# Quarters of the merged halves, norms by the tile, the first `u` earlier, and 52 expert tiles ahead of the gates

## Chip, cores and metric

The kernel runs on one core of one Trainium2 chip. The metric is the device time of one execution in microseconds (us); less is better. The time before is the median of three runs.

## What is computed

One layer of a hybrid encoder block on 512 tokens of width 1024, all in float32. Cut to what the change touches:

```
xn = rmsnorm(x) ;  proj = xn @ w_in                     # queries, keys, values, gates
merged = g0*(y_sb @ w_sb_o) + g1*(y_ml @ w_ml_o) + g2*(y_mem @ w_mem_o)   # g: sigmoid gates
h  = x + merged @ w_out
hn = rmsnorm(h)
qry = hn @ w_peer_q                                     # 8 heads x 2 halves x 128
v1,i1 / v2,i2 = top16 of each half against 128 keys ; top_v, top_c = top16 of the 256 sums
gates = softmax(top_v) ; idx = e1*128 + e2
out = h + sum over the chosen experts of gates * gelu(u[idx] . hn) * v[idx]
```

The experts are computed densely: activations of all 16384 experts for all tokens, in 128 tiles of 128 experts, multiplied by a gate matrix that is zero but at the chosen ones.

## The kernel before, in words

The program is written by hand, one list of instructions for each engine, tied together by counting semaphores; each engine works its list strictly in order. Float32 products are made of a high and a low part of both operands (three matmuls for the projections, two for the experts).

*Items.* All projection weights come as 102 items of 128 x 1024: `load_item` (SP) fills one of four raw buffers, `high_w` (ACT, L962) makes the high part, `low_ws` (POOL, L377) the low part, and PE takes it in `t_item` (L565, result transposed) or `n_item` (L576), 24 matmuls each. `item_done` counts finished items; `high_w(n)` waits until item n-2 is done, since there are two buffers for the pair.

*Start.* SP loads four tiles of `x`, then `mem`, `cols`, `bif` and four weight items (L420). ACT squares four tiles (L954), takes one square root for all four (L955), does the same for `mem`, and makes two weight parts. DVE scales the four tiles of `x` (L1219), then `mem` (L1223). PE turns 4 x 8 blocks (L597), ACT and DVE make the high and low part of `xT` (L973, L1229), and the projection begins.

*Branches.* `branch(b)` on PE makes four items for each of three branches; ACT makes the sigmoid of a gate pair (L1091); DVE multiplies two banks with it (L1436, counted in `br_used`) and adds both to `mergedT` (L1441, counted in `gated`). After all 24 additions ACT copies `mergedT` in four quarters to a high part (L1096), DVE subtracts to make the low part (L1444), and PE begins the output projection (items 78 to 85), after a wait for `gated` 24 and for the first quarter.

*`h`.* DVE adds `x` to the four banks of either half (L1451). Then ACT: four squares (L1103), one root (L1104); DVE: four scalings (L1455); PE: 32 turns after the last scaling (L821); ACT and DVE: high and low part of `hT` (L1109, L1461). Ahead of the squares ACT's list has `high_w` of items 80 to 87 (L1097).

*Queries and experts.* 16 query items with the key scores (`key_scores`, L826), whose copies (`score_copy`) feed DVE's first top-16 lists. DVE then makes second lists for four token tiles one after another (`second_lists`, `winners`, `finish_lists`, `take_lists`, L1555 on). PE meanwhile does N_TOP = 48 expert tiles (`up`, 16 matmuls each); after tiles 20, 30, 40 and 46 (TURN_AFTER) it turns the list of one token tile, waiting for it (`list_ready`). Low parts of these tiles are POOL's (L415), of all later ones DVE's (L1589). Then come 64 gate groups, each of 16 small matmuls on one-hot matrices (L904) between three quarters of an `up` tile, then the remaining tiles, then 128 `down` tiles (L876).

```
N_TOP, PER_BLOCK = 48, 12
EXP_AFTER, TURN_AFTER = (10, 20, 30, 40), (20, 30, 40, 46)
```

Of the kernel before, what the change touches and what calls it, by code (L numbers as in the profile page):

```python
# [59 lines left out]
N_TOP, PER_BLOCK = 48, 12  # L60
# [13 lines left out]
EXP_AFTER, TURN_AFTER = (10, 20, 30, 40), (20, 30, 40, 46)  # L74
# [12 lines left out]
def build(nc, A, out, gates_dram, pre_dram, acts_dram):  # L87
    ctx = ExitStack()
    with ctx:
# [198 lines left out]
        proj_out, n_out, pq_out, h_out = sem("proj_out"), sem("n_out"), sem("pq_out"), sem("h_out")  # L288
# [130 lines left out]
        def _(sp):  # L419
            for i in range(TT):  # L420
                sp.dma_start(xs3[:, i, :], A["x"][i * P:(i + 1) * P, :]).then_inc(x_in[i], 16)
            sp.dma_start(mems3, A["mem"].rearrange("(t p) d -> p t d", p=P)).then_inc(mem_in, 16)
            sp.dma_start(cols[:, :], A["cols"]).then_inc(params_in, 16)
            sp.dma_start(bif[:, :], A["bif"]).then_inc(params_in, 16)
# [133 lines left out]
        def _(pe):  # L558
# [35 lines left out]
            pe.wait_ge(scaled, TT)  # L594
            for k in range(KD):
                for i in range(TT):
                    ins = turn(bank(k)[:, i * P:(i + 1) * P], xs3[:, i, k * P:(k + 1) * P])  # L597
                ins.then_inc(turned, 1)
# [215 lines left out]
            pe.wait_ge(gated, 24)  # L814
            for b in range(2):
                for j in range(4):
                    n = I_OUT + 4 * b + j
                    n_item(n, n % 2, j, 4 * b, gr4, TT, landed=m_lo if b == 0 else None)


            pe.wait_ge(h_normed, 1)  # L821
            for k in range(KD):
                for i in range(TT):
                    ins = turn(bank(k)[:, i * P:(i + 1) * P], hs3[:, i, k * P:(k + 1) * P])
                ins.then_inc(hT_done, 1)
# [116 lines left out]
        def _(act):  # L942
# [9 lines left out]
            for i in range(TT):  # L952
                act.wait_ge(x_in[i], 16)
                link(act.activation(work[:, 0:D], xs3[:, i, :], ACT.Square, accum_out=sums[:, i:i + 1]))  # L954
            act.activation(roots[:, S_X:TT], sums[:, S_X:TT], ACT.Sqrt, bias=eps_col[:, :],  # L955
                           scale=1.0 / D).then_inc(rooted, 1)
            act.wait_ge(mem_in, 16)
            for i in range(MT):
                link(act.activation(work[:, 0:D], mems3[:, i, :], ACT.Square, accum_out=sums[:, TT + i:TT + i + 1]))
            act.activation(roots[:, TT:S_Q], sums[:, TT:S_Q], ACT.Sqrt, bias=eps_col[:, :],  # L960
                           scale=1.0 / D).then_inc(rooted, 1)
# [14 lines left out]
            for n in range(4):  # L976
                act.wait_ge(item_done, n + 1)
                act.activation(projT3[:, n, :], bank(n), ACT.Copy, scale=SBD ** -0.5).then_inc(proj_out, 1)
                high_w(n + 2, (n + 2) % 4)
            with act.Fori(1, I_IF // 4) as i:  # L980
# [107 lines left out]
            with act.Fori(0, 3) as b:  # L1088
                for i in range(4):
                    act.wait_ge(pre_back[i], b * 16 + 16)  # L1090
                    act.activation(gate_s3[:, i, :], gate_s3[:, i, :], ACT.Sigmoid).then_inc(sig_done, 1)  # L1091
                    high_w(b * 4 + (I_BR + i + 2), (I_BR + i + 2) % 4)

            act.wait_ge(gated, 24)
            for q in range(4):
                act.activation(merged_r[:, q * D:(q + 1) * D], mergedT[:, q * D:(q + 1) * D], ACT.Copy).then_inc(m_hi, 1)  # L1096
# [3 lines left out]

            for t in range(TT):
                act.wait_ge(h_out, TT + t + 1)
                link(act.activation(junk, h3[:, t, :], ACT.Square, accum_out=sums[:, S_H + t:S_H + t + 1]))  # L1103
            act.activation(roots[:, S_H:S_H + TT], sums[:, S_H:S_H + TT], ACT.Sqrt, bias=eps_col[:, :],  # L1104
                           scale=1.0 / D).then_inc(h_rooted, 1)
# [9 lines left out]

            def queries(i, last=False):
# [587 lines left out]
```

## Time and profile before

| | us |
|---|---|
| median of 3 runs | 1784.99 (1778.95 to 1785.67) |
| the profiled execution | 1784.44 |
| its span, first to last instruction | 1782.7 |
| PE busy (matmuls) | 1705.3 |
| DVE busy | 1064.6 |
| ACT busy | 763.1 |
| POOL busy | 414.1 |
| mean granted TensorE clock | 0.981 |

The profile is of one execution. "Busy" sums an engine's instructions; matmuls overlap, so a busy PE can still run at half clock. In rows of waits the engine that waited stands left of the arrow, what ended its wait right of it. A granted clock of 1.00 is 2.4 GHz, 0.50 is 1.2 GHz.

### The profile page before, as it was taken

What the parts mean: (1) busy time and instruction counts of PE and PEld (TensorE: products, weight loads), DVE (VectorE), ACT (ScalarE), POOL (GpSimd) and SP (SyncE); (2) the same over time, 40 slices, a digit from 0 to 9 for tenths busy, and PEclk for the clock granted to TensorE, in tenths of its full rate; (3) what the DMA queues carried; (4) which work ended last, traced back from release to release, by engine and by line L of the source; (5) the groups of instructions that cost most, each with busy time, mean ns of one, the idle gap of its engine ahead of it and who ended that gap; (6) DMA issues with size and microseconds to landing.
All of it is one profiled execution on the core that took longest, in us unless ns stands there. A gap on an engine that the chain in (4) does not pass through costs nothing.

```text
span 1782.7 us, 23924 instructions
## 1 busy us (share of the span) xinstructions
PE 1705.3 (96%) x8228; PEld 1379.4 (77%) x8228; DVE 1064.6 (60%) x1860; ACT 763.1 (43%) x924; POOL 414.1 (23%) x246
## 2 busy tenths in 40 slices
PE   6999979998989879999989999999999999999998
PEld 5888757776768668878877888888878888888886
DVE  3116332113468337899998888863366666666664
ACT  5232254441354243345445555554444444444442
POOL 3444533332234323378760000000000000000000
PEclk9999989999999889999999999999999999999999
DMA  4222312221235222156656888876789988888883
GB/s 178 95 94 95 118 65 89 72 89 53 72 141 202 81 83 83 71 187 214 213 177 229 294 289 297 300 293 238 270 290 301 289 293 286 285 290 289 289 289 129
DMA packets 164265, 343.83 MB, mean 193 GB/s; under 512 B 11496, under 2 KB 77032, under 8 KB 162024
## 3 DMA queue, kind: packets, MB, share of 16 engines
q1 hardware_dynamic: 164200, 342.98, 55.7%
q8 instruction: 39, 0.64, 0.2%
q14 instruction: 26, 0.21, 0.0%
HBM read 267.43 MB, written 75.50 MB: 192 GB/s over the span
## 4 chain that ended last, share of the span: by engine, by line
PE 73%; issue 12%; DVE 8%; POOL 5%; ACT 1%; DMA 1%; DVEq 0%; POOLq 0%; SPq 0%; ACTq 0%
PE ps L876 26%; PE ps L867 19%; PE ps L572 12%; POOL w_r L377 5%; PE ps L904 3%; PE ps L806 3%; PE ps L585 3%; PE ps L673 2%; PE ps L682 1%; DMA uraw<-in_u 1%; PE ps L664 1%; DVE picks L1535 1%; PE ps L831 1%; PE ps L718 1%; DVE top_small L1538 1%
## 5 line engine op out<-in xcount | busy, mean ns | idle before, releaser
L876 PE MATMUL ps<-v_r,w_pairs 128*128 128x512 f32 x2048 | 466.0, 390 | 3.2 <-DVE w_pairs L1621 3.2
L876 PEld LDWEIGHTS ps<-v_r,w_pairs 128*128 128x128 f32 x2048 | 385.4, 188 | 83.7 <-DVE v_r L1618 3.6
L867 PE MATMUL ps<-hT_r,u_r 128*128 128x512 f32 x1024 | 409.6, 400 | 5.5 <-POOL u_r L415 3.2
L867 PE MATMUL ps<-x_two,u_r 128*128 128x512 f32 x1024 | 402.7, 393 | 0.0
L377 POOL TENSOR_TENSOR w_r<-w_raw,w_r 128x1024 fp32r<-128x1024 f32 x102 | 248.5, 2437 | 322.2 <-ACT w_r L966 322.2
L1190 ACT ACTIVATE v_r<-vraw 128x1024 fp32r<-128x1024 f32 x128 | 135.7, 1060 | 252.1 <-PE ps L876 248.0
L1618 DVE TENSOR_TENSOR v_r<-vraw,v_r 128x1024 fp32r<-128x1024 f32 x128 | 156.9, 1226 | 145.2 <-ACT v_r L1190 145.2
L572 PE MATMUL ps<-xT_r,w_r 128*128 128x512 f32 x1008 | 238.9, 396 | 0.8 <-DVE pre_stage L1320 0.8
L867 PEld LDWEIGHTS ps<-hT_r,u_r 128*128 128x128 f32 x1024 | 194.7, 190 | 45.8 <-issue 6.1
L867 PEld LDWEIGHTS ps<-x_two,u_r 128*128 128x128 f32 x1024 | 194.8, 190 | 38.8
L572 PEld LDWEIGHTS ps<-xT_r,w_r 128*128 128x128 f32 x1008 | 189.4, 190 | 42.4 <-issue 1.4
L966 ACT ACTIVATE w_r<-w_raw 128x1024 fp32r<-128x1024 f32 x102 | 107.7, 1056 | 240.3 <-PE ps L585 113.8
L1141 ACT ACTIVATE act_stage<-ps 128x512 f32<-128x512 f32 x128 | 76.5, 598 | 192.8 <-PE ps L867 190.4
L1589 DVE TENSOR_TENSOR u_r<-uraw,u_r 128x1024 fp32r<-128x1024 f32 x80 | 97.8, 1223 | 96.5 <-ACT u_r L1133 94.1
L415 POOL TENSOR_TENSOR u_r<-uraw,u_r 128x1024 fp32r<-128x1024 f32 x48 | 138.2, 2891 | 53.2 <-ACT u_r L1133 53.0
L1133 ACT ACTIVATE u_r<-uraw 128x1024 fp32r<-128x1024 f32 x128 | 134.7, 1053 | 16.5 <-DMA uraw<-in_u 16.5
L1320 DVE TENSOR_SCALAR pre_stage<-ps,cols 128x512 f32<-128x512 f32 x24 | 18.0, 750 | 139.3 <-PE ps L572 139.3
L1163 ACT ACTIVATE stage<-ps 128x1024 f32<-128x1024 f32 x64 | 65.5, 1024 | 60.9 <-PE ps L904 60.9
L572 PE MATMUL ps<-hT_r,w_r 128*128 128x512 f32 x384 | 91.0, 393 | 0.0
L1614 DVE TENSOR_TENSOR w_f<-act_in,g_in 128x512 f32<-128x512 f32 x128 | 87.6, 684 | 4.3 <-issue 2.3
L1621 DVE SCALAR_TENSOR_TENSOR w_pairs<-w_pairs,w_f 128x512 fp32r<-128x512 f32 x128 | 87.5, 684 | 0.0
L585 PE MATMUL ps<-w_r,xT_r 128*128 128x512 f32 x384 | 87.2, 389 | 0.0
(218 smaller groups left out, 1802.5 us busy)
## 6 DMA issues: line engine op xcount, KB each, us to landing
uraw<-in_u SPq DMA_DIRECT2D x128, 512.0 KB, 3.6
vraw<-in_v SPq DMA_DIRECT2D x128, 512.0 KB, 5.3
w_raw<-in_w SPq DMA_DIRECT2D x102, 512.0 KB, 3.3
acts_out<-act_stage SPq DMA_DIRECT2D x128, 256.0 KB, 2.2
gates<-stage SPq DMA_DIRECT2D x16, 2048.0 KB, 7.4
g_in<-gates SPq DMA_DIRECT2D x32, 1024.0 KB, 8.2
act_in<-acts_out SPq DMA_DIRECT2D x128, 256.0 KB, 5.2
gates_pre<-pre_stage SPq DMA_DIRECT2D x24, 256.0 KB, 2.2
```

What stands on the lines that cost most here:

```text
L377: pool.tensor_tensor(wr4[:, n % 2, 1, :], raw3[:, n % 4, :], wr4[:, n % 2, 0, :].bitcast(F32), ALU.subtract).then_inc(w_lo_ready, 1)
L415: pool.tensor_tensor(u2[n % 4][:, 1, :], u_raw[n % 4], u2[n % 4][:, 0, :].bitcast(F32), ALU.subtract).then_inc(u_lo, 1)
L572: ins = pe.matmul(bank(b), wr4[:, s, ww, k * P:(k + 1) * P], act[:, wa, k, :], start=k == 0 and ww + wa == 0, stop=k == KD - 1 and ww == 1)
L585: ins = pe.matmul(bank(b0 + t), act[:, wa, 2 * j + k, t * P:(t + 1) * P], wr4[:, s, ww, k * BANK:(k + 1) * BANK], start=j == 0 and k == 0 ...
L867: ins = pe.matmul(bank(s % 2), u2[s][:, w, k * P:(k + 1) * P], x2[:, k, :] if w else hr4[:, 0, k, :], start=i == 0, stop=i == 15, skip_gro ...
L876: ins = pe.matmul(bank(2 * q + h), w2[:, s, w, q * P:(q + 1) * P], v2[s][:, w, h * BANK:(h + 1) * BANK], start=start and w == 0, stop=stop ...
L966: act.activation(wr4[:, q % 2, 0, :], raw3[:, q, :], ACT.Copy).then_inc(w_hi_ready, 1)
L1133: act.activation(u2[s][:, 0, :], u_raw[s], ACT.Copy, scale=KEEP).then_inc(u_hi, 1)
L1190: act.activation(v2[s][:, 0, :], vr[:, s, :], ACT.Copy, scale=KEEP).then_inc(v_hi, 1)
L1589: dve.tensor_tensor(u2[s][:, 1, :], u_raw[s], u2[s][:, 0, :].bitcast(F32), ALU.subtract).then_inc(u_lo_dve, 1)
L1614: dve.tensor_tensor(wf[:, s % 2, :].rearrange("p (b t) -> p b t", t=BLK), ai3[:, s, :].rearrange("p (b t) -> p b t", t=BLK), g4[:, par, :, ...
L1618: dve.tensor_tensor(v2[s][:, 1, :], vr[:, s, :], v2[s][:, 0, :].bitcast(F32), ALU.subtract).then_inc(v_lo, 1)
```

## The change

- Constants: 52 expert tiles ahead of the gates instead of 48, exponentials after tiles 10, 20, 31, 42 and turns after 20, 31, 42, 49. 28 tiles instead of 32 are left behind the gates.
- Start: SP loads the first weight item ahead of `cols`, and `mem` behind four weight items. ACT asks for a square root of a constant first, then squares tile 0, and each tile has its own root; tile 1 is squared on DVE. DVE scales each tile as its root comes; PE turns each tile as it is scaled. `mem` is squared on ACT behind item 0, scaled on DVE behind the low parts of `xT`.
- Merge: the third branch is written out of the loop. ACT copies quarter q, and DVE subtracts it, one item behind its additions. PE waits for `br_used` 24 instead of `gated` 24.
- Output projection: the last item goes token tile by token tile, with a signal (`out_tile`) behind each.
- `h`: root and scaling by the tile, a root of a constant ahead of the squares, PE turns blocks 0 to 3 of a tile as it is scaled and blocks 4 to 7 of all tiles behind that.
- The high part of `u` tile 0 is made behind the copy of query item 100.

```diff
-N_TOP, PER_BLOCK = 48, 12
+N_TOP, PER_BLOCK = 52, 12
-EXP_AFTER, TURN_AFTER = (10, 20, 30, 40), (20, 30, 40, 46)
+EXP_AFTER, TURN_AFTER = (10, 20, 31, 42), (20, 31, 42, 49)
...
# SP
-            sp.dma_start(mems3, A["mem"].rearrange("(t p) d -> p t d", p=P)).then_inc(mem_in, 16)
+            load_item(0, 0)
             sp.dma_start(cols[:, :], A["cols"]).then_inc(params_in, 16)
             sp.dma_start(bif[:, :], A["bif"]).then_inc(params_in, 16)
-            for s in range(4):
+            for s in range(1, 4):
                 load_item(s, s)
+            sp.dma_start(mems3, A["mem"].rearrange("(t p) d -> p t d", p=P)).then_inc(mem_in, 16)
...
# PE
-            pe.wait_ge(gated, 24)
+            pe.wait_ge(br_used, 24)
...
+            take_item(I_PQ - 1)
+            for t in range(TT):
+                for k in (6, 7):
+                    for ww, wa in PARTS:
+                        ins = pe.matmul(bank(4 + t), gr4[:, wa, k, t * P:(t + 1) * P],
...
+                ins.then_inc(item_done if t == TT - 1 else out_tile, 1)
-            pe.wait_ge(h_normed, 1)
-            for k in range(KD):
-                for i in range(TT):
+            for t in range(TT):
+                pe.wait_ge(h_normed, t + 1)
+                for k in range(4):
+                    ins = turn(bank(k)[:, t * P:(t + 1) * P], hs3[:, t, k * P:(k + 1) * P])
...
+            pe.wait_ge(h_out, 2 * TT)
+            for k in range(4, KD):
+                for t in range(TT):
...
# ACT
+            act.activation(roots[:, 60:61], eps_col[:, :], ACT.Sqrt)
+            square_x(0)
+            root_x(0)
+            act.wait_ge(squared, 1)
+            root_x(1)
+            for i in range(2, TT):
+                square_x(i)
+                root_x(i)
...
+            def merged_hi(q):
+                act.wait_ge(gated, 18 + 2 * q)
+                act.activation(merged_r[:, q * D:(q + 1) * D], mergedT[:, q * D:(q + 1) * D], ACT.Copy).then_inc(m_hi, 1)
+            for i in range(4):
+                gate_of(2, i)
+                if i >= 1:
+                    merged_hi(i - 1)
+            merged_hi(3)
             for n in range(I_OUT + 2, I_PQ + 2):
                 high_w(n, n % 4)
+            link(act.activation(roots[:, 60:61], eps_col[:, :], ACT.Sqrt))
             for t in range(TT):
+                c_ = slice(S_H + t, S_H + t + 1)
                 act.wait_ge(h_out, TT + t + 1)
+                link(act.activation(junk, h3[:, t, :], ACT.Square, accum_out=sums[:, c_]))
+                act.activation(roots[:, c_], sums[:, c_], ACT.Sqrt, bias=eps_col[:, :],
+                               scale=1.0 / D).then_inc(h_rooted, 1)
...
+                    if last and s == 2:
+                        high_u(0, 0)
...
# DVE
+            for i in range(4):
+                gate_branch(2, i)
+                if i >= 1:
+                    merged_lo(i - 1)
+            merged_lo(3)
...
+            for t in range(TT):
+                if t < TT - 1:
+                    dve.wait_ge(out_tile, t + 1)
+                else:
+                    dve.wait_ge(item_done, I_OUT + 8)
+                add_x(1, t)
+                if t >= 1:
+                    norm_h(t - 1)
+            norm_h(TT - 1)
```

How instructions stand now, at the two places where order decides. First ACT from the last weight copies of the output projection to the parts of `hT`. Before:

```order
L966 ACTIVATE w_r<-w_raw 128x1024 [waits item_done,w_in3]
L1103 ACTIVATE junk,sums<-h_res 128x1024 [waits h_out]
L1103 ACTIVATE junk,sums<-h_res 128x1024 [waits h_out,act_step] x3
L1104 ACT_TABLE_LOAD
L1104 ACTIVATE roots<-sums,eps_col 128x4 [waits act_step]
L1109 ACTIVATE hT_r<-ps,cols 128x512 [waits hT_done] x8
```

Now:

```order
L1001 ACTIVATE w_r<-w_raw 128x1024 [waits item_done,w_in3]
L1147 ACT_TABLE_LOAD
L1147 ACTIVATE roots<-eps_col 128x1
L1151 ACTIVATE junk,sums<-h_res 128x1024 [waits h_out,act_step]
L1152 ACTIVATE roots<-sums,eps_col 128x1 [waits act_step]
L1151 ACTIVATE junk,sums<-h_res 128x1024 [waits h_out]
L1152 ACTIVATE roots<-sums,eps_col 128x1 [waits act_step]
```

The weight copy at the top is item 87's in both; it waits for the whole output projection, and all squares stay behind it. The table load moved from behind the squares to ahead of them.

Then DVE over the same stretch. Before:

```order
L1451 TENSOR_TENSOR h_res<-ps,x_again 128x512 [waits item_done]
L1451 TENSOR_TENSOR h_res<-ps,x_again 128x512 x3
L1453 RECIPROCAL rstd<-roots 128x4 [waits h_rooted]
L1455 TENSOR_SCALAR h_scaled<-h_res,rstd 128x1024 [waits dve_step]
L1455 TENSOR_SCALAR h_scaled<-h_res,rstd 128x1024 x3
```

Now:

```order
L1512 TENSOR_TENSOR h_res<-ps,x_again 128x512 [waits out_tile] x2
L1518 RECIPROCAL rstd<-roots 128x1 [waits h_rooted]
L1519 TENSOR_SCALAR h_scaled<-h_res,rstd 128x1024 [waits dve_step]
L1512 TENSOR_TENSOR h_res<-ps,x_again 128x512 [waits out_tile]
L1518 RECIPROCAL rstd<-roots 128x1 [waits h_rooted]
L1519 TENSOR_SCALAR h_scaled<-h_res,rstd 128x1024 [waits dve_step]
L1512 TENSOR_TENSOR h_res<-ps,x_again 128x512 [waits item_done]
```

The sums of tiles 2 and 3 now each stand behind a reciprocal that waits for ACT's root of an earlier tile.

## Rows read from the trace of the kernel before

**Rows 1.** The page: busy us (share) xinstructions.
```profile
PE 1705.3 (96%) x8228; PEld 1379.4 (77%) x8228; DVE 1064.6 (60%) x1860; ACT 763.1 (43%) x924; POOL 414.1 (23%) x246
```
**Rows 2.** Waits, whole program: who waited for whom: us, times, longest.
```profile
PE ps L560 <- DVE xs L1219: 14.9, 1, 14.9
...
PE ps L560 <- DVE h_scaled L1455: 10.4, 1, 10.4
...
PE ps L585 <- DVE merged_r L1444: 7.2, 1, 7.2
...
PE ps L560 <- DVE top_small L1543: 5.1, 1, 5.1
```
**Rows 3.** Waits of PE, 760 to 1310.
```profile
PE ps L867 <- POOL u_r L415: 3.2, 1, 3.2
...
PE ps L904 <- DVE onehots L1585: 1.2, 1, 1.2
```
**Rows 4.** Timeline of the start: start, us, engine, line, tile [idle before].
```profile
8.99 1.06 ACT L954 ACTIVATE work<-xs 128x1024 f32<-128x1024 f32 x1
...
10.15 1.28 ACT L955 ACT_TABLE_LOAD   x1
...
11.99 2.74 DVE L1219 TENSOR_SCALAR xs<-xs,rstd 128x1024 f32<-128x1024 f32 x4
...
14.88 5.00 PE L560 MATMUL ps<-ident,xs 128*128 128x128 f32 x32 [14.88 <-DVE xs L1219]
15.32 5.28 POOL L377 TENSOR_TENSOR w_r<-w_raw,w_r 128x1024 fp32r<-128x1024 f32 x2 [11.82 <-ACT w_r L966]
...
18.35 5.34 DVE L1229 SCALAR_TENSOR_TENSOR xT_r<-ps,cols,xT_r 128x512 fp32r<-128x512 f32 x8
...
25.38 0.60 ACT L978 ACTIVATE projT<-ps 128x512 f32<-128x512 f32 x1 [4.10 <-PE ps L572]
```
**Rows 5.** The tile `xs`: time of its four loads from issue to landing.
```profile
DMA to landing us min/median/max: 3.3/5.0/6.6
```
**Rows 6.** Timeline of branches and merge.
```profile
528.90 56.32 PE L806 MATMUL ps<-y_r,w_r 128*128 128x512 f32 x240 [2.34 <-POOL w_r L377]
...
585.34 1.29 DVE L1436 TENSOR_TENSOR gate_s<-ps,gate_s 128x512 f32<-128x512 f32 x2 [0.78 <-PE ps L806]
...
586.55 3.39 DVE L1441 TENSOR_TENSOR mergedT<-mergedT,gate_s 128x512 f32<-128x512 f32 x2
...
591.06 4.63 DVE L1444 TENSOR_TENSOR merged_r<-mergedT,merged_r 128x1024 fp32r<-128x1024 f32 x4 [1.12 <-ACT merged_r L1096]
...
600.77 1.06 ACT L966 ACTIVATE w_r<-w_raw 128x1024 fp32r<-128x1024 f32 x1 [6.91 <-PE ps L585]
```
**Rows 7.** The chain that ended last, 583 to 660: start, us, what.
```profile
592.43 46.34 PE ps L585 x192
...
638.85 1.06 ACT w_r L966
...
649.14 5.32 PE ps L560 x32
```
**Rows 8.** Timeline behind the output projection.
```profile
638.79 2.48 DVE L1451 TENSOR_TENSOR h_res<-ps,x_again 128x512 f32<-128x512 f32 x4 [19.21 <-PE ps L585]
```
**Rows 9.** Windows: stretch, us, PE, PEld, DVE, ACT, POOL busy, PEclk, DMA share, GB/s.
```profile
652.00:653.00 1.00, 1.00 (x9) 1.00 (x8) 0.90 (x2) 0.94 (x2) 0.00 (x0) 0.76 0.00 0
```
**Rows 10.** The chain, expert tiles ahead of and behind the gates.
```profile
759.28 79.15 PE ps L867 x336
...
917.65 23.97 PE ps L867 x96
...
1186.08 93.73 PE ps L867 x412
```
**Rows 11.** Timeline of DVE where it takes the first turned list.
```profile
838.87 0.42 DVE L1550 CAST e_rows<-ps 128x256 bf16<-128x256 f32 x1 [3.13 <-PE ps L560]
```
**Rows 12.** Windows, the gates stage.
```profile
960.00:1186.00 226.00, 225.33 (x1678) 182.78 (x1677) 200.35 (x282) 128.40 (x150) 0.00 (x0) 1.00 0.82 295
```

More of the change, by code:

```diff
@@ L429, in load_item @@
                 sp.dma_start(raw3[:, s, :], A["w"][n]).then_inc(w_in[s], 16)
-            for s in range(4):
+            load_item(0, 0)
+            sp.dma_start(cols[:, :], A["cols"]).then_inc(params_in, 16)
+            sp.dma_start(bif[:, :], A["bif"]).then_inc(params_in, 16)
+            for s in range(1, 4):
                 load_item(s, s)
+            sp.dma_start(mems3, A["mem"].rearrange("(t p) d -> p t d", p=P)).then_inc(mem_in, 16)
             with sp.Fori(1, (I_G + 2) // 4) as i:
@@ L592, in _ @@
             pe.wait_ge(const_made, 3)
-            pe.wait_ge(scaled, TT)
-            for k in range(KD):
-                for i in range(TT):
+            for i in range(TT):
+                pe.wait_ge(scaled, i + 1)
+                for k in range(KD):
                     ins = turn(bank(k)[:, i * P:(i + 1) * P], xs3[:, i, k * P:(k + 1) * P])
-                ins.then_inc(turned, 1)
+                    if i == TT - 1:
+                        ins.then_inc(turned, 1)
             for n in range(4):
@@ L1214, in link @@
                 dve.wait_ge(dve_step, steps[0])
-            dve.wait_ge(rooted, 1)
-            link(dve.reciprocal(rstd[:, S_X:TT], roots[:, S_X:TT]))
+            dve.wait_ge(x_in[1], 16)
+            dve.scalar_tensor_tensor(out=work[:, D:2 * D], in0=xs3[:, 1, :], scalar=1.0, in1=xs3[:, 1, :], op0=ALU.mult,
+                                     op1=ALU.mult, accum_out=sums[:, 1:2]).then_inc(squared, 1)
             for i in range(TT):
+                dve.wait_ge(rooted, i + 1)
+                link(dve.reciprocal(rstd[:, i:i + 1], roots[:, i:i + 1]))
                 dve.tensor_scalar(xs3[:, i, :], xs3[:, i, :], rstd[:, i:i + 1], None, ALU.mult).then_inc(scaled, 1)
-            dve.wait_ge(rooted, 2)
-            link(dve.reciprocal(rstd[:, TT:S_Q], roots[:, TT:S_Q]))
-            for i in range(MT):
-                dve.tensor_scalar(mems3[:, i, :], mems3[:, i, :], rstd[:, TT + i:TT + i + 1], None,
-                                  ALU.mult).then_inc(scaled, 1)
             dve.wait_ge(params_in, 32)
@@ L1231, in _ @@
                                          op1=ALU.subtract).then_inc(xT_out, 1)
+            dve.wait_ge(rooted, TT + 1)
+            link(dve.reciprocal(rstd[:, TT:S_Q], roots[:, TT:S_Q]))
+            for i in range(MT):
+                dve.tensor_scalar(mems3[:, i, :], mems3[:, i, :], rstd[:, TT + i:TT + i + 1], None,
+                                  ALU.mult).then_inc(scaled, 1)
             for k in range(KD):
```

109 lines of the change are left out of this document (56 added, 53 removed).

## The prediction

> **What bounds the kernel now.** I read the page first: TensorE is busy for 1705.3 us, 96% of the span [rows 1]. Nothing here takes a matmul away, so all that can be won is time in which PE waits, and time in which it runs at half clock behind a wait. The list of waits therefore comes second: over the whole program PE waits 14.9 us for the scaled `x`, 10.4 us for the scaled `h`, 7.2 us for the first quarter of the merged halves and 5.1 us for one list of winners [rows 2]; in the stretch of the first expert matmuls come 3.2 us for the first `u` and 1.2 us for the first one-hots [rows 3]. The change touches every one of these six places. Timeline, chain and clock say what ends each wait, and what is late next.
>
> **Part 1, the start.** Now four squares on ACT end at 10.15, one square root for all follows behind a table load of 1.28 us, DVE scales four tiles in 2.74 us from 11.99, PE turns 32 blocks from 14.88 in 5.00 us, and DVE's low parts of `xT`, eight in 5.34 us, begin only at 18.35, because DVE first scaled `mem`. The first item's result is taken at 25.38 [rows 4]. In the change the table is loaded while `x` travels, and the tiles go through one by one. The fourth tile of `x` has landed by 8.99, where its square starts [rows 4]; landings are 3.3 to 6.6 us after issue [rows 5], so some 1.6 us a tile, and the first weights, next in the queue, come at about 10.4, the second, behind `cols` and `bif`, at about 12. Last square and root: 8.9 + 1.2 + 0.3 = 10.4; reciprocal and scaling 1.0 on DVE (2.74 / 4 each), eight turns 1.3, done at 12.7. ACT meanwhile makes the two high weight parts, the second from 12.0 to 13.1; the first high part of `xT` (0.7) and low part (0.7) follow, and PE starts at 14.5. DVE's low parts then pace the first item: 14.5 + 7 x 0.67 + 0.7 (three matmuls) = 19.9, with 0.5 for waits on the way 20.4. POOL's low weights (2.6 each [rows 4]) are ready at 14.1 and 16.7, in time for items 0 and 1. Gain 25.4 - 20.4 = **5.0**. The `mem` squares (2.7 on ACT) now stand behind item 0's copy and its weights (1.7): 4.4 of the item period of 5.44, hidden; without that cover ACT would hold up item 3. Ends: 6.0 if the second weights land early, 2.2 if the first item meets half clock (2.8, priced next).
>
> The table load lasts 1.28 us, to 11.43; root and reciprocal (0.3 + 0.2) fill the rest up to DVE's first scaling at 11.99 [rows 4]. The Trainium skill (ScalarE: Activation LUTs, "What ACT_TABLE_LOAD costs") adds a drain of about 1.38 us to each switch; by that rule the start would gain 1.4 us more and the sum would be 29.4. The trace has no room for such a drain.
>
> **Part 2, merged halves by quarters.** Now the last products of a branch are made at 585.34, added until 589.94, copied and subtracted, and PE starts at 592.43. In the change quarters 0 to 2 are ready or nearly so, and PE waits for `br_used` 24, the last product, alone. What stands ahead of it on DVE is new: three subtractions of 4.63 / 4 = 1.16 us, one per item. The additions ahead end at 589.94 - 5.44 = 584.5, a subtraction ends at 585.7, two products (1.29) at 587.0, PE starts at 587.1 [rows 6]. Products read PSUM; the additions are the ones that POOL's subtraction stretches (3.39 us for two), and they only hold up later quarters, needed from 592.5 on. Gain 5.3. Behind the wait of 7.2 us the first item takes until 600.7, 8.3 us against the 5.44 of the next seven (638.85 - 600.77, divided by 7) [rows 6, 7]: 2.8 us of half clock. PE still waits 1.9 us. Behind the wait of 2.34 us at 528.90 ten items take 56.32 us [rows 6], 1.9 above ten times 5.44; how much a wait of 1.9 us brings no row shows, between nothing and 2.1, so I leave 1.1 us in: gain 5.3 + 2.8 - 1.1 = **7.0**, ends 6.0 and 8.1. ACT's copies (1.06 each) cost nothing: with weight copy and sigmoid it has some 3.2 of 5.44 us to do.
>
> **Part 3, `h` tile by tile.** The diff suggests a chain hidden behind the last item. The order says otherwise. ACT has eight weight copies ahead of the root, and the last waits for all of the output projection: now it starts at 638.85 [rows 7], 0.08 behind the last matmul. In the change it still stands there, and behind it the table load. So ACT: 638.85 + 1.0 + 1.3 + 0.3 = 641.45, then square and root, 1.4 a tile. On DVE the sum for tile 2 stands behind the scaling of tile 0, that for tile 3 behind tile 1. Root 0 comes at 642.9, tile 0 is scaled at 643.9, sum 2 (0.62 each [rows 8]) ends at 644.6, square 2 at 645.8, and by the same steps root 3 at 647.7, tile 3 scaled at 648.7. PE then has 20 of 32 turns left: 20 x 5.32 / 32 = 3.3 [rows 7], query item 0 starts at 652.0 instead of 649.14 + 5.32 = 654.5. Gain 2.4, less 0.1 for half clock: **2.3**. Ends 3.1 (sums do not hold up squares) and 1.2 (half clock further into the item).
>
> The granted clock was half until 652 and 0.76 on average from 652 to 653 [rows 9], so it rose there, and PE had issued only transposes since 649.14. The Trainium skill (TensorE: Matmul & The Clock Gate, "PE-mode transpose") says that transposes do not count as activity for the clock; the row disagrees, and by the rule the first item behind fewer turns would cost 2.8 us more and the sum would be 25.2.
>
> **Part 4, the first `u` and 52 tiles.** The key scores end at 759.28 - 3.2 = 756.1. High `u` 0 now comes one item earlier on ACT, behind item 100's copy, and POOL's part follows there, so up(0) starts at 756.1; up(1) needs copy, high part and POOL's part behind the scores: 0.6 + 1.06 + 2.4 = 4.1 against a tile of 93.73 / 412 x 16 = 3.64 us [rows 10], 0.4 left: gain 2.8. Score copy 13 slips by 0.6, covered by DVE's idle time before the next list. The first 336 matmuls take 79.15 us, 2.8 above 336 x 0.2275: half clock behind the wait, gone. At turn 0 it is DVE that waits, 3.13 us for PE [rows 11]; with PE earlier that goes, and lists 1 to 3 come 3.1 earlier. Turn 2 stands after tile 42 now: PE arrives 7.3 - 5.6 = 1.7 later than before, the list 3.1 earlier, so 0.3 of the 5.1 remains: 4.8. The 96 matmuls behind it take 23.97, 2.1 above pace [rows 10], gone as well; so is the 1.2 for the one-hots, since DVE has them while PE does tiles 50 and 51. Together 2.8 + 2.8 + 4.8 + 2.1 + 1.2 = **13.7**. Check by the clock face: 756.1 + 0.4 + 52 x 3.64 + 4 turns x 0.4 + 0.3 = 947.7, against 946.8 + 4 x 3.64 = 961.4 before: 13.7 as well. The four tiles themselves are moved, not saved. Ends: 15.0 (no waits left), 11.0 (one fall of the clock remains).
>
> **Sum.** 5.0 + 7.0 + 2.3 + 13.7 = 28.0. The profiled execution took 1784.44 us (span 1782.7), 0.55 below the median of 1784.99: 1784.4 - 28.0 = 1756.4, forecast **1756 us**.
>
> **The rivals.**
> - *The clock stays down.* Turns now come in bursts with gaps. If they do not raise the clock, the first items of start, output and queries run at half: 2.8 + 2.8 + 1.7 = 7.3 back, 1763.7. For it speaks the wait of 2.34 us that sufficed; against it rows 9. This is also what the skill's rule above would do.
> - *Lists late.* POOL's subtraction costs a DVE addition up to 2.1 us (3.39 for two against 0.62 each). If each of lists 1 and 2 meets one more, turn 2 waits 4.2 more and half clock returns (2.1): 1762.7. Nothing in the order favours it; the new phase of POOL against DVE is chance.
> - *The gates stage becomes DVE's.* From 960 to 1186 DVE is busy 200.35 of 226 us [rows 12], some 60 groups, 0.42 us of slack in each. If the phase gained ahead of the gates makes one-hots wait for the `u` parts, a group grows from 3.75 us. At 0.31 us a group, over 64 groups, the gain shrinks to 0.5% (1776.2); from 0.6 on it ends slower, 1795. Against it: PE is busy 225.33 of these 226 us, and no instruction of the stage moves.
> - *More than forecast:* all upper ends, 32.2, 1752, or with a run as low as the lowest before, 1749.
>
> **How the numbers follow.** A measurement of this kernel tells apart some 0.5%, 8.9 us. Forecast 0.62, clock 0.14, lists 0.12, more 0.06, gates stage 0.06, of it 0.04 within 0.5% and 0.02 slower. Lower ends together give 2.2 + 6.0 + 1.2 + 11.0 = 20.4, 1764; the two middle rivals lie at 1762.7 and 1763.7; below, 1752 less 3 for the spread of runs. Range 1749 to 1765. Faster 0.94, same 0.04, slower 0.02.
>
> **What would show it.** Right: item 0 taken near 20.4; 1.9 us of PE wait before the output projection; ACT's last weight copy just behind the last output matmul and 9.9 us from there to the last scaled tile; no wait at turn 2 or at the first gate group; first gate group near 947.7 - 14.3 = 933.4. Wrong: a PE wait over 3 us at the merge, half clock through item 0 of the queries, a turn that waits for a list, or gate groups above 3.8 us.

## The result, and the profile after

| | before | changed |
|---|---|---|
| median of 4 runs (us) | 1785.33 (1778.95 to 1787.12) | 1761.14 (1758.62 to 1761.64) |
| ratio, 95% interval | | 0.9868 [0.9842, 0.9894] |
| span of the profiled execution (us) | 1782.7 | 1759.6 |
| mean granted clock | 0.981 | 0.987 |

The changed kernel is 24.2 us faster by the medians and 23.1 by the spans; 28.0 had been forecast. Among the runs of the kernel before that the experiments are compared with there is one of 6193 us; it is left out of the ratios. The page of the changed kernel, part 1:

```profile
PE 1699.8 (97%) x8228; PEld 1374.2 (78%) x8228; DVE 1067.0 (61%) x1864; ACT 761.2 (43%) x928; POOL 433.5 (25%) x250
```

PE's number of instructions is the one of before [rows 1], so the gain is waiting and clock. To see where it lies, I took the same seven points from the timelines of both kernels: item 0 of the projection taken by ACT, last branch matmul, last matmul of the output projection, query item 0 taken, first expert matmul, first gate group, end. The span is the sum of the stretches between them. The four tiles moved ahead of the gates are 14.56 us of PE time; they are taken off in front of the gates and added back behind them.

| stretch (us) | before | changed | gain | forecast |
|---|---|---|---|---|
| start to item 0 taken | 25.38 | 19.98 | 5.4 | 5.0 |
| to the last branch matmul | 559.84 | 562.97 | **-3.1** | 0 |
| to the last output matmul | 53.53 | 45.57 | 8.0 | 7.0 |
| to query item 0 taken | 21.22 | 19.98 | 1.2 | 2.3 |
| to the first expert matmul | 99.31 | 95.86 | 3.5 | } 13.7 |
| to the first gate group | 187.50 | 193.54 - 14.56 | 8.5 | } |
| to the end | 835.92 | 821.70 + 14.56 | -0.3 | 0 |
| sum | 1782.7 | 1759.6 | 23.1 | 28.0 |

The second line is the surprise: nothing in that stretch was changed. The list of waits of the changed kernel, PE's (waiter, what ended the wait: us in total, times, longest):

```profile
PE ps L675 <- POOL work L359: 10.1, 1, 10.1
PE ps L561 <- DVE xs L1271: 7.7, 1, 7.7
...
PE ps L561 <- DVE h_scaled L1519: 6.4, 4, 5.2
```

The wait for `xs` has halved and that for `h_scaled` lost 4.0 of 10.4 [rows 2]; the one for `work`, 6.9 in a timeline of before, is now 10.1. The start, from the timeline of the changed kernel (start, length, engine, line, what, number, idle time before):

```profile
0.81 1.28 ACT L972 ACT_TABLE_LOAD   x1 [0.81 <-PEq L1769]
...
13.34 5.36 DVE L1276 SCALAR_TENSOR_TENSOR xT_r<-ps,cols,xT_r 128x512 fp32r<-128x512 f32 x8 [2.15 <-ACT xT_r L1008]
...
14.23 11.15 PE L573 MATMUL ps<-xT_r,w_r 128*128 128x512 f32 x48 [0.96 <-DVE xT_r L1276]
19.98 0.60 ACT L1013 ACTIVATE projT<-ps 128x512 f32<-128x512 f32 x1 [2.63 <-PE ps L573]
```

The table load is out of the way, and DVE's eight low parts, 5.36 us from 13.34, pace item 0, as argued. The merge and `h`, from the same view:

```profile
584.68 15.50 PE L586 MATMUL ps<-w_r,merged_r 128*128 128x512 f32 x67 [1.74 <-DVE gate_s L1487]
...
628.62 1.06 ACT L1001 ACTIVATE w_r<-w_raw 128x1024 fp32r<-128x1024 f32 x1 [4.38 <-PE ps L828]
629.69 1.28 ACT L1147 ACT_TABLE_LOAD   x1
...
633.59 0.68 DVE L1512 TENSOR_TENSOR h_res<-ps,x_again 128x512 f32<-128x512 f32 x1
...
637.48 0.75 DVE L1519 TENSOR_SCALAR h_scaled<-h_res,rstd 128x1024 f32<-128x1024 f32 x1
638.28 4.53 PE L561 MATMUL ps<-ident,h_scaled 128*128 128x128 f32 x20 [0.34 <-DVE h_scaled L1519]
```

PE waits 1.74 us at the merge, for the last product (`gate_s`). Item 87's weight copy starts 0.1 us behind the last output matmul, with the table load behind it, and the sum for tile 2 (633.59) stands behind the scaling of tile 0. The 20 last turns take 4.5 us. The clock there (view by windows: stretch, length, PE busy, granted clock):

```profile
633.00:638.00 5.00, 3.35 (x12) 0.50 0.23 52
...
642.00:643.00 1.00, 1.00 (x5) 0.50 0.48 193
643.00:644.00 1.00, 1.00 (x6) 0.97 0.00 0
```

It is half through all 32 turns and 0.6 us into the first query item.

### The profile page after: what moved, and what is told of

It reads as the page before. It is cut to its first block, busy times and chain, and to the rows that moved or that the text cites. A ratio compares the mean times of both kernels' runs of the same rounds, so it can differ in the third digit from the quotient of the medians.

```text
span 1759.6 us, 23909 instructions
## 1 busy us (share of the span) xinstructions
PE 1699.8 (97%) x8228; PEld 1374.2 (78%) x8228; DVE 1067.0 (61%) x1864; ACT 761.2 (43%) x928; POOL 433.5 (25%) x250
## 4 chain that ended last, share of the span: by engine, by line
PE 67%; DVE 13%; issue 12%; POOL 5%; DMA 2%; ACT 2%; POOLq 0%; DVEq 0%; SPq 0%; ACTq 0%
PE ps L895 26%; PE ps L886 14%; PE ps L573 11%; POOL w_r L377 5%; PE ps L923 3%; PE ps L808 3%; PE ps L586 2%; PE ps L675 2%; DMA uraw<-in_u 1%; DVE picks L1611 1%; PE ps L684 1%; DVE picks L1601 1%; PE ps L666 1%; DVE cand L1578 1%; PE ps L720 1%
## 5 line engine op out<-in xcount | busy, mean ns | idle before, releaser
L415 POOL TENSOR_TENSOR u_r<-uraw,u_r 128x1024 fp32r<-128x1024 f32 x52 | 156.7, 3028 | 38.6 <-ACT u_r L1168 38.3
L1665 DVE TENSOR_TENSOR u_r<-uraw,u_r 128x1024 fp32r<-128x1024 f32 x76 | 92.9, 1223 | 90.9 <-ACT u_r L1168 88.5
```

The lines of the kernel that those rows point to most:

```text
L415: pool.tensor_tensor(u2[n % 4][:, 1, :], u_raw[n % 4], u2[n % 4][:, 0, :].bitcast(F32), ALU.subtract).then_inc(u_lo, 1)
L1665: dve.tensor_tensor(u2[s][:, 1, :], u_raw[s], u2[s][:, 0, :].bitcast(F32), ALU.subtract).then_inc(u_lo_dve, 1)
```

## The experiments

Eleven kernels and the changed one once more. Each was compared with the kernel before on the same chip, whose runs lay between 1779 and 1790 us. Since totals spread by that much, the readings rest on the stretches of one profiled execution each, and on medians where these agree; where they do not, it is said.

### The four parts alone

Each is the kernel before with the lines of the diff that belong to one part.

**Start.** 

> The kernel before with the new start alone. What is measured: the total, the time at which item 0 of the projection is taken (before 25.38 us), and the granted clock at 248 to 256 and at 434 to 441 us, where the changed kernel lost 1.4 and 1.7 us against before although nothing is changed there. Theory A (the clock takes those 3.1 us back because the same waits now meet it at another time): item 0 taken near 20.0, gain 5.4 up to 245 us, half clock for the suffix matmuls at 248 to 253 and a fall of the clock near 435, so that 2.0 to 2.6 us are left of the gain at the branches, total about 1782. Theory B (the time is lost by the parts joined later, or by chance from run to run): gain of 5.0 to 5.4 kept to the end, total about 1779.5. Theory C (the squares of mem behind item 0 cost an item's time): the gain is already below 4 at 60 us.

**Merge.** 

> The kernel before with the merged halves by quarters alone. By the reading of the two traces: PE waits 1.7 to 1.9 us instead of 7.2 between the branches and the output projection, and its first item takes 5.9 instead of 8.3, so gain 7.0 to 7.9, total 1777 to 1778. Rival (the clock falls behind the short wait when it meets it at another time): first item 8.3 again, gain 5.3, total about 1779.7. Rival (the gain is given back at the scaled h): the stretch from the last output matmul to the first query item is longer than 15.7 us.

**`h` by the tile.** 

> The kernel before with root, scaling and turns of h tile by tile alone. By the prediction: item 87's weight copy and the table load still stand between the last output matmul and the first square; last tile scaled 9.9 us after that matmul, item 0 of the queries starts 13.4 us after it instead of 15.6, gain 2.3. By the trace of the changed kernel: the turns run at half clock because they come in bursts behind waits, item 0 starts at 13.9 and is taken 20.0 us after the last output matmul instead of 21.2: gain 1.2, total about 1784. If the low figure were only the phase of the clock, item 0 would take 5.45 here and the gain be 1.8 or more.

**First `u` and 52 tiles.** 

> The kernel before with u tile 0's high part one item earlier and 52 tiles ahead of the gates alone. By the prediction 13.7 us, total 1771.6; by the trace of the changed kernel 11.7, total 1773.5, because list 0 comes 1.9 later than I took it and PE waits 1.8 us for the low part of tile 52 at the gates. Theory P (phase of POOL's subtractions against DVE's lists is chance): with the start of the stretch shifted against the changed kernel, another number of the FIND_INDEX groups is stretched from 0.3 to 2.3 us, and turn 0 is ready at another distance from the last key score than 73.9 us. Rival (the stretching is fixed by the order): 73.9 again, within 0.3.

| alone | median (us) | ratio, 95% interval | what its own stretch gained (profile) |
|---|---|---|---|
| start | 1780.59 | 0.9975 [0.9962, 0.9989] | 5.3, of which 3.0 go again before the branches end |
| merge | 1775.42 | 0.9953 [0.9934, 0.9971] | 8.0 |
| `h` | 1783.44 | 0.9995 [0.9981, 1.0009] | 1.7 |
| first `u`, 52 tiles | 1776.60 | 0.9952 [0.9933, 0.9971] | 3.4 + 8.5 = 11.9 |

Against the expectations: in `only_start` item 0 was taken at 20.12 us, and the gain held up to the suffix sums, so theory C is out. Between A and B the totals do not decide: 1780.59 lies between 1782 and 1779.5, and the profiled execution was the slowest of the twelve (1774.54 to 1783.83). `only_merge` gained its 8.0, but the last rival's condition was met in small: query item 0 started 16.1 us behind the last output matmul instead of 15.5, because the 32 turns took 5.95 us instead of 5.32, and 0.6 went back. In `only_h` the start came at 13.8, and the item behind it took 5.76 us, neither the 5.45 named there nor the 6.04 of the changed kernel. In `only_experts` list 0 was ready 74.1 us behind the last key score, as the rival of theory P has it; behind the last gate group PE waits 1.5 us for the low part of the next `u` tile, which the kernel before does not, and the stretch from the first gate group to the end is 1.8 us longer; the median shows 8.4 of the 11.9 us.

The ratios alone add up to 1.25% (22 us) against 1.32% joined, within the intervals. The loss between item 0 and the branches came with the start alone. From item 0 to the last branch matmul `only_start` takes 562.85 us, the three with the old start 559.98, 559.84 and 560.38. Two places make the most of it in this profile, the suffix sums at 248 to 254 us and the matmuls behind the wait for `y_ml` at 434. Start alone, timeline:

```profile
247.87 2.07 PE L675 MATMUL ps<-work,neg_tri 128*128 128x512 f32 x2 [10.11 <-POOL work L359]
249.74 2.77 PE L675 MATMUL ps<-work,neg_ones 128*128 128x384 f32 x6
252.30 1.49 PE L675 MATMUL ps<-work,neg_tri 128*128 128x384 f32 x2
...
433.70 1.12 PE L718 MATMUL ps<-rows,sel 4*128 4x512 f32 x2 [1.82 <-DVE y_ml L1387]
434.75 4.12 PE L720 MATMUL ps<-projT 128*128 128x512 f32 x8
```

The same places of the kernel before:

```profile
253.10 2.08 PE L673 MATMUL ps<-work,neg_tri 128*128 128x512 f32 x2 [6.90 <-POOL work L359]
254.97 2.24 PE L673 MATMUL ps<-work,neg_ones 128*128 128x384 f32 x6
257.04 0.81 PE L673 MATMUL ps<-work,neg_tri 128*128 128x384 f32 x2
...
437.59 1.12 PE L716 MATMUL ps<-rows,sel 4*128 4x512 f32 x2 [1.82 <-DVE y_ml L1364]
438.64 2.42 PE L718 MATMUL ps<-projT 128*128 128x512 f32 x8
```

The wait for `y_ml` is 1.82 us in both, and behind it eight matmuls take 4.12 us in one and 2.42 in the other. At the suffix sums POOL's result ends the wait, so half clock ahead of it costs nothing and half clock behind it costs time: in this profile PE runs the item ahead fast, waits longer, and pays behind the wait.

### The same start, 4.7 us late

```diff
-            for i in range(2, TT):
-                square_x(i)
-                root_x(i)
+            for i in [2] + [3] * 5:
+                square_x(i)
+                if i == 2:
+                    root_x(i)
+            root_x(3)
```

> The changed kernel with the square of x tile 3 made five times over instead of once, so that everything behind it comes 4 x 1.18 = 4.7 us later and nothing else differs. Theory A (the 3.1 us lost between item 0 and the branches are the clock's, which meets the same waits at another time): item 0 is taken near 24.7, close to the 25.38 of the kernel before, the suffix matmuls near 252.5 run at full clock as before, and from item 0's taking to the last branch matmul it is 559.8 to 560.5 us as in the kernel before and in three kernels with its start; total 1761.1 + 4.7 - 3.1 = 1762.7. Theory S (the loss comes with the structure of the new start, its tiles and its DMA order): 562.9 again, total 1765.8.

Item 0 was taken at 25.73 (24.7 expected), and item 0 to last branch matmul took 560.38 us. Timeline of this kernel at the two places:

```profile
253.49 2.07 PE L675 MATMUL ps<-work,neg_tri 128*128 128x512 f32 x2 [6.88 <-POOL work L359]
...
257.63 0.81 PE L675 MATMUL ps<-work,neg_tri 128*128 128x384 f32 x2
...
439.28 2.42 PE L720 MATMUL ps<-projT 128*128 128x512 f32 x8
```

With the structure of the new start and the time of the old one, both losses are gone: theory A, by the profile. The total does not show it: the median is 1767.14 us (1764.83 to 1769.20, four runs), 2.3 above the profiled execution, which was the fastest of the four, and 6.0 above the changed kernel, where S says 4.7 and A 1.6. So A rests on profiles alone.

### The changed kernel again: a third such place

> The changed kernel once more, on the same chip as the three that follow, as their measure. In its first profile the clock fell behind the 1.82 us wait for y_ml at 448.30 us (the two groups of matmuls behind it took 1.90 and 4.63 us); in three later kernels with the same code up to there the same wait at 448.09, 448.39 and 448.59 us left the clock at full pace (1.12 and 2.42), and the branches began 3.3 us earlier. If that fall is chance from execution to execution, this profile shows either and the runs spread over 1756 to 1763; if it is fixed by the program, it falls again and the median is 1761.

1761.30 us median (1760.02 to 1762.43), ratio 0.9862 [0.9838, 0.9886]; item 0 came 0.9 us later than in the first profile, and all stretches behind it are the same within 0.2 us. Yet within the stretch up to the branches the loss lies elsewhere. In this second profile of the same kernel:

```profile
250.47 2.09 PE L675 MATMUL ps<-work,neg_ones 128*128 128x384 f32 x6
...
419.62 4.63 PE L720 MATMUL ps<-projT 128*128 128x512 f32 x8
```

Behind the same wait of 10.1 us the suffix sums ran at full clock this time (2.09 instead of 2.77 us), and the 1.6 us spared there were lost again between 418 and 433 us, where the eight matmuls had taken 3.50 in the first profile; `turns_first` does the same. The kernels with the old start move their falls as well: `only_experts` and `only_n52` lost 3.3 us behind the `y_ml` wait at 440 us, and got 1.6 back behind the next wait and 1.6 in the branches, where the kernel before loses. So in one and the same kernel the places moved when everything came 0.9 us later, which speaks for theory A more than the two places themselves do. Why four executions with the new start all end up 3.0 to 3.2 us behind, no run explains.

The next wait for `y_ml`, 1.82 us like the one before it, in this kernel:

```profile
449.27 1.69 PE L718 MATMUL ps<-rows,sel 4*128 4x512 f32 x2 [1.82 <-DVE y_ml L1416]
450.89 4.63 PE L720 MATMUL ps<-projT 128*128 128x512 f32 x8
455.18 6.33 PE L573 MATMUL ps<-xT_r,w_r 128*128 128x512 f32 x24
```

and in `turns_later` (below), whose code is the same up to this point:

```profile
448.59 1.12 PE L718 MATMUL ps<-rows,sel 4*128 4x512 f32 x2 [1.82 <-DVE y_ml L1416]
449.64 2.42 PE L720 MATMUL ps<-projT 128*128 128x512 f32 x8
451.82 5.70 PE L573 MATMUL ps<-xT_r,w_r 128*128 128x512 f32 x24
```

Over the three groups that is 3.4 us. Of the profiles with the new start, undelayed, four fell here (waits ending at 448.30, 448.38, 449.07, 449.27) and three did not (448.09, 448.39, 448.59). The times interleave, so neither the program nor the time since its start decides. The three that did not fall were run on one occasion, but so was `start_delay`, which fell at 451.22. The kernel before falls at this place as well (450.60), so it is no part of the 3.1 us; it is what makes three of the kernels below 3.3 us better in their first stretches than they are by their edits. The four runs of this time kept to 1760.0 to 1762.4, which looks fixed rather than left to chance, but one of the first four was 1758.6. What decides stays open.

### Part 3: what stands on ACT's list

`table_early` moves one line:

```diff
+            link(act.activation(roots[:, 60:61], eps_col[:, :], ACT.Sqrt))
             for n in range(I_OUT + 2, I_PQ + 2):
                 high_w(n, n % 4)
-            link(act.activation(roots[:, 60:61], eps_col[:, :], ACT.Sqrt))
```

> The changed kernel with the root of a constant, and so its table load, ahead of the weight copies of items 80 to 87 on ACT instead of behind them. By the prediction's working of part 3 the table load of 1.28 us stands between the last output matmul and the first square: the last tile is scaled at 8.4 instead of 9.7 us behind that matmul, gain 1.3 (0.3 more or less by the clock of the turns), total about 1759.8. Rival: the tables change back for the copies, a load appears behind item 87's copy again, and nothing is gained.

`copy_late` in addition leaves item 87 (`I_PQ + 1`) out of that loop and copies it behind the four roots:

```diff
-            for n in range(I_OUT + 2, I_PQ + 2):
+            for n in range(I_OUT + 2, I_PQ + 1):
...
                 act.activation(roots[:, c_], sums[:, c_], ACT.Sqrt, bias=eps_col[:, :],
                                scale=1.0 / D).then_inc(h_rooted, 1)
+            high_w(I_PQ + 1, (I_PQ + 1) % 4)
```

> The changed kernel with the root of a constant ahead of the weight copies, and item 87's weight copy, which waits for the whole output projection, behind the last root of h. By my reading this copy is what keeps the squares from running beside the last output item. Then square 0 starts at 3.4 us before the last output matmul's end, the last tile is scaled 3.9 us behind it instead of 9.7, and query item 0 starts at about 8.1 instead of 13.9: gain 5.8 against the changed kernel, total about 1755.3; item 87's low part is ready at 7, needed at 13.5. Rival (DVE's order, sums of tiles 2 and 3 behind the scalings of 0 and 1, holds the chain as much as the copy): gain 2 to 3. Rival (the clock falls in the shorter wait and stays down through the first query item): gain 3.

`turns_first` builds on `copy_late` and changes PE's order:

```diff
-            for t in range(TT):
+            for t in range(TT - 1):
                 pe.wait_ge(h_normed, t + 1)
...
+            pe.wait_ge(h_out, 2 * TT)
+            for t in range(TT - 1):
+                for k in range(4, KD):
+                    turn(bank(k)[:, t * P:(t + 1) * P], hs3[:, t, k * P:(k + 1) * P])
+            pe.wait_ge(h_normed, TT)
+            for k in range(KD):
+                turn(bank(k)[:, (TT - 1) * P:TT * P], hs3[:, TT - 1, k * P:(k + 1) * P]).then_inc(hT_done, 1)
```

> The changed kernel with item 87's weight copy and the table load out of the way, and also the turns of h reordered: all eight blocks of tiles 0 to 2 while the last tile is squared, rooted and scaled, so that 8 turns instead of 20 stand behind the last scaling. With 20 turns (4.07 us, half clock) query item 0 started 7.6 us behind the last output matmul and was taken at 13.3. Theory: start at 5.5 to 6.0, then DVE's low parts, 5.4 us for eight, pace the item, taken at 11.0 to 11.5; gain 2 us against the kernel with the copy moved, 8 to 9 against the changed kernel. Rival: the clock is half through the item, because less stands ahead of it, and 1.5 of the 2 go back.

| kernel | last output matmul to query item 0 started, taken (us) | median | ratio, 95% interval |
|---|---|---|---|
| before | 15.47, 21.22 | 1785.33 | 1 |
| changed | 13.94, 19.98 | 1761.14 | 0.9868 [0.9842, 0.9894] |
| `table_early` | 11.98, 17.74 | 1757.56 | 0.9848 [0.9834, 0.9862] |
| `copy_late` | 7.57, 13.33 | 1752.89 | 0.9828 [0.9813, 0.9843] |
| `turns_first` | 6.04, 11.81 | 1755.78 | 0.9827 [0.9806, 0.9848] |

The table load alone gave 2.0 rather than 1.3 at the item's start, 2.2 at its end. Only 1.0 of it is the chain: the last tile was scaled 8.7 us behind the last output matmul instead of 9.7 (8.4 expected; tile 0's scaling lasted 1.38 instead of 0.75 us beside POOL's subtraction, and the sum for tile 2 stands behind it). The other 1.0 is the clock, which rose within the 20 turns (3.5 instead of 4.5 us). With the copy out of the way too, 6.4 and 6.7 us are gained against the changed kernel, 5.8 expected; both rivals fall. ACT and DVE in `copy_late`, whose last output matmul ends at 624.98:

```profile
621.65 1.06 ACT L1150 ACTIVATE junk<-h_res 128x1024 f32<-128x1024 f32 x1 [0.97 <-DVE h_res L1512]
...
627.91 0.75 DVE L1519 TENSOR_SCALAR h_scaled<-h_res,rstd 128x1024 f32<-128x1024 f32 x1
```

The first square now starts 3.3 us ahead of that end and the last scaling is done 3.7 behind it, 6 us earlier than in the changed kernel. `turns_first` gains 1.5 more in its stretch, 2 expected. Its timeline has a new releaser:

```profile
631.58 2.84 PE L561 MATMUL ps<-ident,h_scaled 128*128 128x128 f32 x24 [0.97 <-DVE h_scaled L1519]
635.33 11.17 PE L573 MATMUL ps<-hT_r,w_r 128*128 128x512 f32 x48 [0.91 <-DMA keysT<-in_keysT]
```

The key matrix, whose load waits for the last sum of `h`, is late next: 0.91 us. By totals `copy_late` and `turns_first` cannot be told apart: the profile of `turns_first` met the fall at 449 us, and another near 1190 (clock 0.76 for 6 us behind PE's 2.2 us wait for a low part of `u`), and `copy_late`'s met neither. Both are 1.7% below the kernel before. Against the changed kernel on the same chip, run again, the median of `turns_first` is 5.5 us lower and its stretch 8.2 us shorter; of the 8.2 us by which the median of `copy_late` is lower, some 3.4 are the clock at 449 us.

### Part 4: what paces the expert stretch

> The changed kernel with the turns of lists 1 and 2 one expert tile later (32 and 43 instead of 31 and 42). PE then waits for neither (0.62 and 1.44 us in the changed kernel), the turn of list 3 comes 2.1 earlier, and DVE, which waited 3.1 us for it, takes it 2.1 earlier: first gate group 191.5 instead of 193.54 us behind the first expert matmul, total about 1759.1. If the lists' times are set by DVE's and POOL's order and not by chance, lists 0 to 2 are ready at 74.1, 118.0 and 159.9 as before. Rival: DVE's low part of tile 52 and the one-hots are late next, PE's wait there grows from 1.8 to 3 or more, and nothing is left of it.

> The kernel before with u tile 0's high part one query item earlier alone. By the prediction's working, which adds its terms: 2.8 for the wait and 2.8 for the half clock behind it, total 1779.4. By my reading now, that the second lists (DVE and POOL) pace this stretch and not PE: PE meets turn 2 six us earlier and waits for the list as much longer (11 instead of 5.1 us), first gate group 190 to 191 us behind the last key score as before, gain 0 to 1, total 1784 to 1785.

> The kernel before with 52 tiles ahead of the gates and the later turns alone. By the prediction's working 4.8 for the wait at turn 2, 2.1 for the half clock behind it and 1.2 for the one-hots, 8.1 in all, total 1776.9. By my reading now, the start of the expert tiles (3.2 us of wait and 2.8 of half clock) is then on the path again, since the four more tiles leave the lists time: first gate group 7.5 to 8.0 us earlier than before once the four moved tiles (14.56) are taken off, and the two parts together, 12.0, are more than the sum of each alone.

In the table the last key score is the first expert matmul less PE's wait ahead of it.

| kernel | query item 0 taken to first gate group, moved tiles taken off | list 1, 2, 3 ready behind the last key score | PE waits for lists |
|---|---|---|---|
| before | 286.8 | 116.7, 160.6, 178.9 | 5.1 |
| `only_u0` | 280.0 | 118.0, 154.2, 178.0 | 4.2 |
| `only_n52` | 277.7 | 116.8, 160.2, 185.8 | 0 |
| changed | 274.8 | 118.0, 159.9, 183.3 | 2.1 |
| `turns_later` | 274.7 | 118.0, 161.9, 183.2 | 0.6 |

`only_u0` refutes my expectation: 1778.66 us, ratio 0.9960 [0.9947, 0.9974], gain 6.9 us by the profile. The lists did not hold their places; list 2 came 6.4 us earlier than in the kernel before. The timeline shows what made it faster: while PE waits 4.2 us for list 1, no `u` buffer comes free, POOL pauses for 7.65 us, and DVE's instructions in that pause are short.

```profile
875.59 4.50 DVE L1526 TENSOR_TENSOR picks<-top_small,iota_top 128x2048 f32<-128x2048 f32 x2
882.19 6.02 POOL L415 TENSOR_TENSOR u_r<-uraw,u_r 128x1024 fp32r<-128x1024 f32 x2 [7.65 <-ACT u_r L1120]
```

In the kernel before, with POOL at work, the same pair of DVE instructions took 6.70 us; the sums of the candidates behind it (L1503, L1502 before) took 2.28 us here and 4.48 there. A wait of PE for a list so speeds up the next list. The 5.6 us that the prediction sums for this edit were exceeded, not by its reasons alone. `only_n52` gives 1779.80, ratio 0.9966 [0.9956, 0.9977], 9.1 us by the profile (7.5 to 8.0 expected, 8.1 by the prediction's terms). The two alone make 16.0 us, joined 12.0; so part 4 is less than the sum of its halves, the reverse of what I had written for `only_n52`. The chain of waits says why. In `only_u0` it is the lists up to the turn of list 1, and mostly PE and POOL behind it. In `only_n52` it is PE from start to end:

```profile
761.46 79.17 PE ps L867 x336
840.63 0.33 PE ps L560 x3
840.96 39.93 PE ps L867 x176
...
```

In the changed kernel it is DVE's lists from the last scores to turn 2, and PE only from there:

```profile
743.70 0.59 ACT scores L1162
744.32 0.88 DVE top_lists L1554 x4
...
899.03 4.48 DVE top_small L1614 x2
904.32 0.55 PE ps L561 x3
904.87 25.58 PE ps L886 x112
```

With the four more tiles alone the lists have slack and PE is the bound; with the earlier `u` alone the lists bind up to turn 1 and the next one comes sooner; together DVE's lists bind up to turn 2, and 4.0 us are cut off. `turns_later`, TURN_AFTER (20, 32, 43, 49), 1758.22 us, ratio 0.9854 [0.9835, 0.9873], gains 0.1 us in this stretch and not 2.1. List 2 came 2 us later as well, and POOL's low parts were late next:

```profile
PE ps L886 <- POOL u_r L415: 1.4, 3, 0.5
```

They had cost 0.5 us in the changed kernel. List 2's last multiplication is stretched by POOL here (2.50 us) and is not in the changed kernel (0.29). The wait of 1.8 us for a low part that two expectations place at the first gate group lies behind the last one in the changed kernel (it ends at 1196.32), outside this stretch. The lower total of `turns_later` comes from the clock at 449 us.

## Why the prediction was right or wrong

**Part 1, right.** Item 0 was taken at 19.98, 20.4 forecast; PE began at 14.23 instead of 14.5, DVE's low parts paced it, the `mem` squares cost nothing. What was missing was a term for where half clock falls later: 3.1 us by the profiles. The ratio of the twelve runs of `only_start` leaves 4.5 us of the 5.3 (interval 2.0 to 6.8), so the size of that loss in a usual execution stays open.

**Part 2, mis-sized low.** PE started 1.73 us behind the last branch matmul, 1.9 forecast. I had left 1.1 us for half clock behind that wait; the first item took 5.85 us against 5.44, so 0.4 of it was needed. The part gained 8.0, and 8.0 alone too.

**Part 3, mechanism right, one term mis-sized.** Last tile scaled at 9.7 us behind the last matmul, 9.9 forecast, with the copy, the load and the crossed order where they had been read. The step that failed is "20 x 5.32 / 32 = 3.3" together with "0.1 for half clock": the row of 5.32 us held turns at both levels of the clock, and 20 turns that stay at half take 4.5. Item 0 of the queries so started 1.5 us earlier behind the last output matmul instead of 2.4, and took 6.04 us instead of 5.75 where 0.1 had been allowed: together the missing 1.1. `copy_late` shows that the item 87 copy and the load were on the path and DVE's crossed order was not the bound.

**Part 4, sum too high by 1.7.** The waits at the first `u` and half clock behind them went as forecast (3.5 us and full clock). The step that failed is "the list 3.1 earlier, so 0.3 of the 5.1 remains". Measured from the last key score, list 0 came 2.1 us later than before (74.1 against 72.0), list 1 1.3 later, list 2 only 0.7 earlier, list 3 4.5 later. PE waited 0.6 us for list 1 and 1.4 for list 2, 2.1 where 0.3 had been left: this is the missing 1.7. The first gate group came at 937.90 instead of 933.4: 3.1 - 0.4 - 1.0 + 1.1 + 1.7 = 4.5. "The new phase of POOL against DVE is chance" holds only in part: in seven profiles of six kernels with this code the lists came within 0.1 us of each other, whatever ran ahead. But with the expert code of before it was not so: list 0's last multiplication took 2.34 us in the kernel before and in `only_start`, 0.29 in `only_merge` and `only_h`, and lists 1 to 3 came 1.1 to 1.2 us earlier in these two.

**The rivals.** "The clock stays down" was half right in mechanism: at the turns of `h` it did stay down, at start and output projection it did not, and the loss came at places the rival did not name. "Lists late" happened in small: the last multiplication of lists 1 and 3 was stretched from 0.29 to 2.5 and 2.2 us by POOL, but PE waited 2.1 us for lists in all, less than before. The gates stage did not change: 239.4 us from its first to its last matmul against 239.3.

**The whole.** The errors have both signs, +0.4 and +1.0 against -3.1, -1.1, -1.7 and -0.3, and leave the forecast 4.9 us too optimistic by the spans. The largest one belongs to no part of the working; that it stayed at 3.1 is not something the forecast had reason to count on.

## What to carry over

Compare two profiles stretch by stretch between fixed points of the program, the unchanged stretches too: here the largest error of the forecast lay in code that nobody had touched, and running the same code at another time (a delay, the same kernel twice) showed the loss gone or at another place, which the totals could not show. A hidden chain is only hidden if nothing ahead of it on its engine waits for the work it should hide behind; one weight copy and one table load in the wrong place on ACT's list were worth 6.7 us (0.6 of it the clock), and the tile-by-tile rewrite of `h` around them brought 1.2. Gains of two edits add up only while the same engine stays the bound between them, so ask for each pair which chain is second.

## What the hardware showed that was not expected

- The same wait of 1.82 us, for the same operand, was followed by eight matmuls in 2.42 us or in 4.1 to 4.6 us: granted clock 1.00 or down to 0.50. Waits that ended 0.01 us apart (448.38 and 448.39) went either way. A fall cost 1.7 us at 434 and 3.4 at 449 us.
- The clock rose while PE issued nothing but transposes. In `copy_late` it went from 0.50 to 1.00 between 632.25 and 632.75 us, when a gapless run of 20 turns had gone on since 628.72 and the first query matmul came at 632.55. In `only_merge` it is plainer: turns since 642.02, granted clock 0.71 from 646.50 to 646.75 and 1.00 behind that, first query matmul at 647.72. The rows of `copy_late`:

```profile
632.00:632.25 0.25, 0.25 (x3) 0.50 0.00 0
632.25:632.50 0.25, 0.25 (x3) 0.63 1.11 180
632.50:632.75 0.25, 0.25 (x4) 1.00 0.38 98
```

- A multiplication of 128x128 on DVE took 0.29 us in a gap of POOL's subtractions, and as long as POOL still had to go where it began within one. Timeline of the changed kernel, lists 1 and 2:

```profile
859.83 2.38 POOL L415 TENSOR_TENSOR u_r<-uraw,u_r 128x1024 fp32r<-128x1024 f32 x1 [0.30 <-ACT u_r L1168]
859.88 2.48 DVE L1619 TENSOR_TENSOR top_small<-top_small 128x128 f32<-128x128 f32 x1
...
901.22 2.39 POOL L415 TENSOR_TENSOR u_r<-uraw,u_r 128x1024 fp32r<-128x1024 f32 x1
903.97 0.29 DVE L1619 TENSOR_TENSOR top_small<-top_small 128x128 f32<-128x128 f32 x1
```

The first begins 0.05 us behind POOL's and ends 0.15 behind it; the second falls into a gap of POOL. Which of the four lists is hit repeats from kernel to kernel with this code, as said above. The Trainium skill (SBUF — State Buffer, "SBUF: two separate sides") calls the port pair of the two engines an exclusive lock that the one that starts first holds for its whole instruction; these rows agree with it.
